# Filler products on TensorE in the waits of a two-block network, and an earlier load of the square root's table

**Profiler page.** One profiled execution on the slowest core, in us unless ns is written; L12 is line 12 of the kernel. 1 busy time (PEld: TensorE's weight loads), 2 busy tenths in 40 slices (PEclk: granted clock), 3 DMA queues, 4 the chain that ended last, 5 costly groups with the idle time before them and its releaser, 6 DMA issues. The chain is left out here.

```text
span 2489.0 us, 28760 instructions
## 1 busy us (share of the span) xinstructions
PE 2265.9 (91%) x11500; PEld 1846.4 (74%) x11500; DVE 1473.2 (59%) x2150; ACT 690.5 (28%) x854; POOL 750.6 (30%) x441
## 2 busy tenths in 40 slices
PE   5999987997889999999999996789976898999986
PEld 3887876576767888888888885678856686888875
DVE  4674425896847887777666664519894424731223
ACT  4104412676122222222222223205114312111121
POOL 0222211111716566556653222110001431212240
PEclk8999999898989999999999997799987998999998
DMA  6595421232212333343333110353336321111111
GB/s 247 191 316 171 142 96 50 103 111 86 102 51 82 109 118 109 117 124 110 115 117 103 51 43 9 125 148 100 106 109 235 140 92 64 51 48 46 43 51 68
DMA packets 111504, 267.40 MB, mean 107 GB/s; under 512 B 10311, under 2 KB 56039, under 8 KB 108265
## 3 DMA queue, kind: packets, MB, share of 16 engines
q1 hardware_dynamic: 108372, 260.45, 31.3%
q10 hardware_dynamic: 3000, 5.15, 0.6%
HBM read 222.79 MB, written 59.54 MB: 113 GB/s over the span
## 5 line engine op out<-in xcount | busy, mean ns | idle before, releaser
L2365 POOL TENSOR_TENSOR w_lo<-w_staged,w_hi 128x1024 fp32r<-128x1024 f32 x66 | 161.9, 2453 | 377.2 <-ACT w_hi L2460 377.1
L235 POOL TENSOR_TENSOR w_lo<-w_staged,w_hi 128x1024 fp32r<-128x1024 f32 (+1 forms) x34 | 83.5, 2455 | 242.2 <-ACT w_hi L202 242.1
L1275 PE MATMUL ps_in<-h_hi,w_hi 128*128 128x512 f32 x400 | 126.6, 398 | 6.5 <-DVE h_lo L650 6.1
L1267 POOL TENSOR_TENSOR w_lo<-w_staged,w_hi 128x1024 fp32r<-128x1024 f32 x23 | 58.2, 2531 | 229.8 <-ACT w_hi L1254 229.8
L368 POOL TENSOR_TENSOR w_lo<-w_staged,w_hi 128x1024 fp32r<-128x1024 f32 x24 | 58.1, 2419 | 227.9 <-ACT w_hi L351 227.9
L376 PE MATMUL ps_odd<-o_hi,w_hi 128*128 128x512 f32 x384 | 120.9, 396 | 4.0 <-DVE o_lo L650 4.0
L1275 PE MATMUL ps_in<-h_lo,w_hi 128*128 128x512 f32 x400 | 124.4, 392 | 0.0
L1275 PE MATMUL ps_in<-h_hi,w_lo 128*128 128x512 f32 x400 | 124.0, 391 | 0.0
L2267 DVE SCALAR_TENSOR_TENSOR ada_acc<-x_ctx,cond,ada_acc 128x512 f32<-128x512 f32 x112 | 119.8, 1101 | 2.0
L2460 ACT CAST w_hi<-w_staged 128x1024 fp32r<-128x1024 f32 x66 | 68.9, 1044 | 187.6 <-PE ps_dn L2401 187.6
L376 PE MATMUL ps_odd<-o_lo,w_hi 128*128 128x512 f32 x384 | 119.1, 392 | 0.0
(11 more groups left out here) (485 smaller groups left out, 5595.7 us busy)
## 6 DMA issues: line engine op xcount, KB each, us to landing
w_staged<-in_w_ff SPq DMA_DIRECT2D x66, 512.0 KB, 3.6
x_ctx<-in_w_ada SPq DMA_DIRECT2D x48, 512.0 KB, 5.2
x_in<-in_w_ada SPq DMA_DIRECT2D x16, 1024.0 KB, 7.9
scratch_bias<-scratch_line SPq DMA_DIRECT2D x32, 512.0 KB, 7.3
att_bias<-scratch_bias SPq DMA_DIRECT2D x32, 512.0 KB, 3.3
w_staged<-in_w_in SPq DMA_DIRECT2D x17, 512.0 KB, 4.7
ada_w<-in_w_ada SPq DMA_DIRECT2D x8, 1024.0 KB, 19.3
scratch_cp<-ff_shared SPq DMA_DIRECT2D x16, 384.0 KB, 6.0
```

Source lines behind the costliest of these rows:

```text
L235: nc.gpsimd.tensor_tensor(st.lo[i % 2][:, 0:widths[i]], st.staged[i % 2][:, 0:widths[i]], st.hi[i % 2][:, 0:widths[i]].bitcast(F32), ALU.s ...
L1267: nc.gpsimd.tensor_tensor(st.lo[i % 2][:, :], st.staged[i % 2][:, :], st.hi[i % 2][:, :].bitcast(F32), ALU.subtract).then_inc(st.split, 1)
L1275: last = nc.tensor.matmul(ps[i % 2][:, a:a + BANK], u[i % 2][:, k * P:(k + 1) * P], r[:, k, a:a + BANK], start=(k == 0 and part == 0), sto ...
L2365: nc.gpsimd.tensor_tensor(st.lo[i % 2][:, :], st.staged[i % 2][:, :], st.hi[i % 2][:, :].bitcast(F32), ALU.subtract).then_inc(st.split, 1)
```

**Starting point.**

| | before |
|---|---|
| median of 3 executions | 2489.1 us (2487.6 to 2489.88) |
| profiled execution | 2490.87 us, span 2489.0 us |
| mean granted TensorE clock | 0.946 of full |
| TensorE (PE) busy | 2265.9 us, 91% of the span, 11500 matmul records |
| weight loads (PEld) busy | 1846.4 us |
| VectorE (DVE) busy | 1473.2 us |
| ScalarE (ACT) busy | 690.5 us |
| GpSimd (POOL) busy | 750.6 us |

**Task.**

```python
def rms_norm(x, w):
    xf = x.astype(jnp.float32)
    y = xf * lax.rsqrt(jnp.mean(xf * xf, axis=-1, keepdims=True) + EPS)
    return (y * w.astype(jnp.float32)).astype(x.dtype)
...
        h = modulate(rms_norm(x, attn_norm_w[i]), sh_a, sc_a)
        proj = h @ w_in[i]
...
def even_branch_out(ya, ub, z, glu_w, glu_b, f_w, w_out):
    ya = jax.nn.gelu(ya)
    ya = ya * jax.nn.sigmoid(ya @ glu_w.astype(jnp.float32) + glu_b.astype(jnp.float32))
    yb = fnet_mix(ub, f_w)
    y = jnp.concatenate([ya, yb], axis=-1).astype(z.dtype) * jax.nn.silu(z)
    return y @ w_out
...
        hl = rmsnorm(xl, norm_g[l]) * (1.0 + scale[:, None]) + shift[:, None]
...
        xl = xl + gate[:, None] * out_l.astype(xl.dtype)
...
    return rmsnorm(xl, final_g)
```

**Change tried.** A new helper issues n products of constants (ones, 128x128, with 256 columns of the constants, all f32) into a place in PSUM that nothing reads before it is written anew. It is called

- in `project`, `odd_mixer`, the input projection and `gated_ffn`, after the norm's products and ahead of the wait for the first weight and activation strips: 3 products at mix, eo and oo, 9 at u, 10 at glu, 9 in the odd mixer, 5 in the input projection, 9 in the feed-forward part;
- in a `project` with a norm behind it, 8 products after the last strip's, ahead of the column sums;
- in `spread`, ahead of its wait, 2 products, for the norms behind a `project` (elsewhere 0).

In a `project` with a norm behind it, ScalarE also executes one square root of ones into the norm's small tile, ahead of the squares of the last three strips, so that the root's table is loaded there.

```diff
+def keep_warm(nc, g, room, n):
+    for _ in range(n):
+        nc.tensor.matmul(room, g.ones[:, :], g.consts[:, 0:2 * P], start=True, stop=True)
...
 def project(nc, st, name, weights, n, kb, rhs_hi, rhs_lo, tokens, evacuator, evacuate, store=None, before=(), beside=None, stats=None,
-            after=None, ahead=(), tail=None):
+            after=None, ahead=(), tail=None, warm=0):
...
+    if stats is not None:
+        stats.warm = 2
...
                 if beside is not None:
                     beside.scalar(act, i)
+                if stats is not None and i == n - 1:
+                    stats.load_root(act)
                 settle(i - 2)
...
             for b in before:
                 b.tensor(pe)
+            keep_warm(nc, st.g, ps[0][:, 0:2 * P], warm)
             pe.wait_ge(st.split, base + 2)
...
             if stats is not None:
+                pe.wait_ge(st.evacuated, taken + n - 1)
+                keep_warm(nc, st.g, ps[n % 2][:, 0:2 * P], 8)
                 stats.sums(pe)
...
+    warm = 0
+
+    def load_root(self, act):
+        self.nc.scalar.activation(self.cols[:, :], self.g.ones[:, 0:self.tiles], ACT.Sqrt)
+
     def spread(self, pe):
+        keep_warm(self.nc, self.g, self.ps[:, BANK:BANK + 2 * P], self.warm)
         pe.wait_ge(self.nm.inverted, 2 * self.n0 + 2)
...
+            keep_warm(nc, g, ps[0][:, 0:2 * P], 9)      # odd_mixer
...
+            keep_warm(nc, g, ps[0][:, 0:2 * P], 5)      # input projection
...
+            keep_warm(nc, g, ps_up[0][:, 0:2 * P], 9)   # gated_ffn
```

More of the change, by code:

```diff
@@ L3265, in build @@
         st = Streams(nc, whole)
+        st.g = g
         with ExitStack() as ctx:
@@ L3306, in build @@
                     before=(SplitParts(nc, nm, mixed, KD, hi, lo), LoadStrips(x[:, :, :], g.dram["x"], x_loaded[0])),
-                    beside=S5Parameters(nc, g, f, ctx, par), stats=rms, ahead=[g.dram["w_ff"][i] for i in range(2)])
+                    beside=S5Parameters(nc, g, f, ctx, par), stats=rms, ahead=[g.dram["w_ff"][i] for i in range(2)], warm=3)
         mixing.close()
@@ L3357, in build @@
                 project(nc, st, "u", g.dram["w_u"], K5, KD, hi, lo, LS, "vector", chunked, to_u,
-                        before=(context, latents), ahead=[g.dram["w_fz"][i] for i in range(2)], tail=first_matrices)
+                        before=(context, latents), ahead=[g.dram["w_fz"][i] for i in range(2)], tail=first_matrices, warm=9)
             entering.close()
@@ L3392, in build @@
             project(nc, st, "glu", g.dram["w_glu"], K5, K5, hi, lo, L, "scalar", gate, before=(gelu,) + loads, after=mix,
-                    ahead=[g.dram["w_eo"][i] for i in range(2)])
+                    ahead=[g.dram["w_eo"][i] for i in range(2)], warm=10)
         if stop == "even_y":
@@ L3402, in build @@
                     before=(SplitParts(nc, nm, y, KD, hi, lo), LoadStrips(x[:, :, :], g.dram["x2"], x_loaded[1])), stats=rms,
-                    ahead=[g.dram["w_opc"][i] for i in range(2)])
+                    ahead=[g.dram["w_opc"][i] for i in range(2)], warm=3)
         if stop == "even":
@@ L3420, in build @@
             project(nc, st, "oo", g.dram["w_oo"], KD, KD, hi, lo, L, "vector", residual(x, G_1, 1),
-                    before=(SplitParts(nc, nm, odd, KD, hi, lo),), stats=rms)
+                    before=(SplitParts(nc, nm, odd, KD, hi, lo),), stats=rms, warm=3)
         store_output(nc, g, x, rms)
```

**Predicted.** TensorE bounds the kernel, busy 2265.9 of 2489.0 us. Spreads 5.2, sums 4.0, table load 2.0 and block starts 3 us make about 14 us, all on the path: 2475 us, between 2469 and 2485.

**Effect.** Run time stayed within half a per cent, down by 0.25%.

| | before | with the change |
|---|---|---|
| median, 20 executions each | 2489.29 us (2484.85 to 2493.63) | 2483.09 us (2478.34 to 2485.84) |
| ratio | | 0.9975, 95% interval 0.9968 to 0.9981 |
| profiled execution, its span | 2490.87 us, 2489.0 us | 2482.31 us, 2480.5 us |
| mean granted clock | 0.946 | 0.960 |
| PE busy, records | 2265.9 us, 11500 | 2292.9 us, 11662 |

The kernel is 6.2 us faster (0.25%), 4.7 to 8.0 by the interval. 2475 us was predicted.

What follows compares the result with a forecast made beforehand.

Steps and rivals of the forecast that it cites:

- 11 at the three norms: Norms behind a projection: spreads 5.2 us, column sums 4.0 together, table load 2.0.
- 1.75 us off each spread and 1.2 off the sums: Norm chain: spread gains 1.75 us at full clock; sums take about 1.75 instead of 3.5 or 2.96 us.
- the eight fillers fit in the gap: Ahead of a norm's sums: eight fillers make 3.5 us against a wait of 3.72.
- The table load: Root's load of 1.28 us in the three norms: taking it early gives 1.0, 0.8 and 0.2, 2.0 us.
- n2: Norm where a slow gain computation hides the load: only 0.2 us from it, plus spread and sums at full clock.
- Square after the early Sqrt needed no load: Norms' squares: Square needs no table of its own, so the early root load survives.
- only 0.4 to 0.8 us comes back at each of seven starts, 3 us in all: Block starts: first 5 us at half clock, but TensorE waits for split strips; nothing at the gated projection.
- nine fillers (3.9 us) fit: Start of the odd mixer: nine fillers make 3.9 us against a wait of 3.97.
- the way to the other side: Fillers run at half speed, don't hold the clock, push each norm out some 6 us: 2505 us; slower: 0.05.

**Why the prediction was wrong: two norms gave what was expected, the third little, the block starts nothing, and one of them cost.**

The kernel became 6.2 us faster (ratio 0.9975, 0.9968 to 0.9981), where 14 us had been forecast, 11 at the three norms and 3 at the block starts. The norms gave 8.0, the starts took 2.2.

**Main cause of the outcome: the clock held through two of the three norms.** With the norms' parts of the change alone (eight fillers ahead of the sums, two ahead of the spread, and the early root) the kernel took 2480.7 us against 2489.5 before. At the final norm the sums took 1.95 us instead of 2.96, the spread 1.95 instead of 3.78. The stretch from the projection's last products to the first store went from 15.2 to 11.5 us, and from 17.8 to 14.5 at the norm n5 ahead of the odd mixer. The forecast of 1.75 us off each spread and 1.2 off the sums came out there at 1.8 and 1.0, and the eight fillers fit in the gap as forecast: 3.62 us, with 0.27 us of wait left.

**The table load: right in kind and size.** With the early root alone the kernel took 2486.9 us, 2.6 us less than before. TensorE's wait ahead of the spread fell by 1.06 us at the final norm, by 0.85 at n5 and by nothing at n2, against 1.0, 0.8 and 0.2 forecast. The fillers' share is the rest, about 6 us by difference. Square after the early Sqrt needed no load, as forecast. ScalarE's loads after the change are three at the early root and two at the old place (the other norms'), and the Square's line has none:

```profile
L621 ACT ACT_TABLE_LOAD x3 | 3.8, 1283 | 0.1
L584 ACT ACT_TABLE_LOAD x2 | 2.6, 1283 | 0.0
```

The Trainium skill, "ScalarE: Activation LUTs", section "Table sets: the hidden batching unit", says that cheap functions such as copy and identity are in every set. The trace agrees for Identity and for the copy that makes the weights' high parts, and shows the same of Square. The Trainium skill, "ScalarE activation tables: per-element evaluation and per-set limits", section "What a function is on this engine", gives 1283 ns for a load, which is the mean here too.

**The step that failed first: "only 0.4 to 0.8 us comes back at each of seven starts, 3 us in all".** The forecast said that TensorE waits there for split strips at a pace of 2.5 or 2.35 us, and still put 0.4 to 0.8 us on the path, with no row behind it. What counts is when the third activation strip arrives, from which on twelve products follow at once. At the odd mixer it began 4.97 us after the first strip both before and after. At half clock TensorE's weight loads had waited 0.20 us for that split, so it had just kept up; with a full clock they waited 1.27 us. The same stage took 269.5 us before and 269.4 after, the projection oo 88.7 both times. The input projection took 299.2 us in the kernels with and without fillers, glu 52.0 to 52.3, eo 88.5 to 88.8. With only the fillers at the block starts the kernel took 2492.7 us (ratio 1.0008, 0.9999 to 1.0018): no gain.

**The step that was missing: a filler that overruns.** The forecast let nine fillers (3.9 us) fit by the wait of 3.97 us at the odd mixer, and looked at no other start's wait; fillers at half speed were named as the way to the other side and given a small chance. At one place, the projection u, they didn't fit. There TensorE first waits for GpSimd's low parts of the context, so that the fillers began 6.5 us behind the spread's start, of the 7.8 us after which the first product was ready: 1.3 us were left. The nine took 5.84 us, with the clock at 0.50 from 1576 to 1578 us. The first product came 12.0 us after the spread's start instead of 7.8. The stage ended 2.2 us longer (95.4 against 93.2 us), so about 2.0 of the 4.2 came back. They came from the clock: u's start isn't paced by the splits, as the forecast had it for every start. With nine matmuls to a strip TensorE ran without a break at half clock (0.50 up to 1582 us, 0.78 in the four behind), and with the change at full clock (1.00 from 1580 us on). So a full clock is worth about 2 us at u, and fillers that fit in the 1.3 us might have earned some of it; no run tried fewer. Without the fillers at u, all others in place, the stage took 92.5 us and the kernel 2480.9 us. At the feed-forward part's start the nine fillers took 4.85 us behind a half-clock spread and cost about 0.3 us in the same way.

**The term that was mis-sized: n2, the norm ahead of the feed-forward part.** 3.7 us were forecast, 1.0 came. The sums gained 1.6 us (1.95 instead of 3.57), but 0.2 went again between sums and spread, the clock fell during the two fillers, the spread took 3.79 us as before, and the overrun behind it took 0.3. In two other kernels with the same code at the norms this one gave 1.8 and 2.5 us. In three of three traces with two fillers ahead of the spread and none among the sums the clock fell there, within them or as the spread began, while at n5 and n6 it held in four of five each. Five fillers in place of two didn't help: they ran partly at half clock, took 3.93 us, and the spread came 1.6 us late. With four fillers among the sums the clock held there, in the one trace taken, though it fell at n5 and n6 in that execution. So the hold is partly chance, and why n2 fares worse than n5 stays open. The Trainium skill, "TensorE: Matmul & The Clock Gate", section "Part 1: The HAM clock gate (the "warmup" mystery)", says that the monitor's window runs free of the kernel, so that the point of a change shifts from run to run. The traces agree: the same nine fillers at u took 5.84 and 7.00 us in two kernels, and the same code at n5 ran its spread in 2.02 us in four and in 3.42 us in one.

**The sum by stages.** The norms gave 1.0 + 3.3 + 3.7 = 8.0 us, u cost 2.2: 5.8 us, and 6.2 were measured. The two profiled executions differ by 8.5 us; the other 2.7 lie ahead of the first of these norms. The first product of the input projection stood at 53.2 us before the change and at 51.6 after it, but at 51.1 to 51.9 in four kernels without fillers at the starts, so those 1.6 us aren't the change's. Another 2.4 came in the differential attention, which was not changed (182.2 and 179.8 us from its first product to its last). The projection mix took 1.2 us more (97.0 instead of 95.8). About as much arose at a strip in its middle, behind a wait of 6.2 us for weights, where nothing was changed: the clock came back at another moment. Before the change and then after it:

```profile
669.50:671.50 2.00, 1.99 (x5) 1.61 (x6) 2.00 (x2) 0.00 (x0) 2.00 (x2) 0.50 0.53 127
671.50:673.50 2.00, 2.00 (x9) 1.59 (x8) 1.72 (x2) 0.24 (x1) 1.92 (x2) 0.77 0.33 135
```

```profile
667.60:669.60 2.00, 2.00 (x6) 1.61 (x5) 1.80 (x2) 0.16 (x1) 1.97 (x1) 0.50 0.39 147
669.60:671.60 2.00, 2.00 (x7) 1.53 (x6) 1.07 (x1) 0.89 (x1) 1.96 (x2) 0.63 0.01 2
```

The products began at 669.51 and at 665.69 us. By the shares of full clock in these stretches (0.77 and 0.63) it came back about 2.9 us after that before the change, and 5.4 us after it with the change: 2.5 us more at half clock, which costs half of that. Five kernels without fillers at the start of mix took 95.8 to 96.6 us for it and three with them 96.5, 97.0 and 98.9, so whether those three fillers cost something as well stays open.

**What to carry to other kernels.**

Fillers on an idle TensorE pay where the short products behind them stand in a serial chain: here 3.3 and 3.7 us at two norms, of which about 1 us is a table load taken out of the chain, and 1.0 to 2.5 at a third, where the clock did not hold. They pay nothing at a block start whose first steps are paced by another engine, whatever the clock (the odd mixer's stage: 269.5 and 269.4 us); look there at the wait that remains at half clock, and if TensorE still waits, leave it. Where it doesn't, as at u, the full clock is worth something (2.0 us), but only if the fillers fit. Count a filler at half-clock cost (for 128x256 in f32 0.43 us at full clock; nine took 7.0 us at u, 0.78 each, at a mean clock of 0.59) and from the moment when the queue reaches it, not from the start of the wait, and keep the sum under what is left.

**What the runs showed of the hardware.**

- The granted clock fell while TensorE was busy without a break in its fillers (the norm ahead of the feed-forward part, 0.53 from 718.80 us on), after eight sums at full clock and a 0.55 us gap.
- With one and the same norm code the clock held in some executions and fell in others: at the norm ahead of the odd mixer and at the final one it held in four of five traces each, and fell in the same one.
- A product of 128x128 weights on 128x256 data in f32 shows as two records and took 0.43 us at full clock (16 records in 3.45 us of weight loads). The eight column sums took 1.95 us at full clock and 3.57 at half, with the weight loads busy for nearly all of it (1.86 of 1.94 us in the stretch from 715.70 us, 2.60 of 2.60 in 717 to 721 before), so these follow the clock as well.
